# A seven-product gate tile in a two-block transformer kernel: where the value tile's weights are split, where two blocks of x are turned, and when the last weight pieces are rounded

**Trace summary.** How to read it: one execution, slowest core, us unless ns; L and a number is a source line. 1 busy time by engine, 2 the same in 40 slices (tenths; PEclk the granted TensorE clock), 3 DMA queues, 4 the chain that set the end, 5 groups by cost and what they waited for, 6 DMA issues and landing times.

```text
span 2668.1 us, 33130 instructions
## 1 busy us (share of the span) xinstructions
PE 2624.9 (98%) x13424; PEld 2234.2 (84%) x13424; DVE 1545.7 (58%) x2398; ACT 1077.6 (40%) x1782; POOL 555.2 (21%) x556
## 2 busy tenths in 40 slices
PE   9999999999999999999999999999999999999999
PEld 8888888888887788889988889888888888888887
DVE  7637547574757444357776555564646676664533
ACT  4334334242454222237653333342424685433322
POOL 0000010000021000025531222122322685322220
PEclk9999999999999999999999999999999999999999
DMA  5322225422232444453332232322323110332322
GB/s 161 123 99 79 95 79 190 153 95 95 90 100 82 123 89 104 102 103 105 102 111 95 79 111 87 107 91 80 123 82 99 46 33 32 95 101 78 122 63 79
DMA packets 276400, 259.05 MB, mean 97 GB/s; under 512 B 40324, under 2 KB 266647, under 8 KB 276247
## 3 DMA queue, kind: packets, MB, share of 16 engines
q1 hardware_dynamic: 276231, 256.93, 32.2%
q10 hardware_dynamic: 16, 0.00, 0.0%
HBM read 242.23 MB, written 14.68 MB: 96 GB/s over the span
## 4 chain that ended last, share of the span: by engine, by line
PE 87%; DVE 6%; ACT 3%; issue 3%; POOL 2%; POOLq 0%; ACTq 0%; DVEq 0%
PE bank L1470 25%; PE bank L1472 25%; PE bank L1471 25%; PE bank L1570 3%; PE bank L1571 2%; PE bank L1572 2%; DVE Wl L2274 1%; PE bank L1658 1%; POOL Wl L2880 0%; DVE Pl L2290 0%; PE bank L1722 0%; DVE Wl L2280 0%; ACT Ph L1972 0%; POOL TMP L2921 0%; DVE bank L2381 0%
## 5 line engine op out<-in xcount | busy, mean ns | idle before, releaser
L1470 PE MATMUL bank<-Hh,Wl 128*128 128x512 f32 x1752 | 688.7, 393 | 1.0 <-DVE Hl L2333 0.8
L1471 PE MATMUL bank<-Hl,Wh 128*128 128x512 f32 x1752 | 682.2, 389 | 0.0
L1472 PE MATMUL bank<-Hh,Wh 128*128 128x512 f32 x1752 | 682.2, 389 | 0.0
L2274 DVE TENSOR_TENSOR Wl<-RAW,Wh 128x1024 fp32r<-128x1024 f32 (+2 forms) x372 | 462.7, 1287 | 118.5 <-ACT Wh L1871 117.6
L1871 ACT ACTIVATE Wh<-RAW 128x1024 fp32r<-128x1024 f32 (+2 forms) x406 | 393.1, 1019 | 244.8 <-PE bank L1472 202.2
L1470 PE MATMUL bank<-Ph,Wl 128*128 128x512 f32 x1152 | 451.9, 392 | 0.8 <-DVE Wl L2274 0.5
L1472 PE MATMUL bank<-Ph,Wh 128*128 128x512 f32 x1152 | 448.6, 389 | 0.0
L1471 PE MATMUL bank<-Pl,Wh 128*128 128x512 f32 x1152 | 448.2, 389 | 0.0
L1470 PEld LDWEIGHTS bank<-Hh,Wl 128*128 128x128 f32 x1752 | 329.1, 188 | 71.3 <-issue 1.7
L1472 PEld LDWEIGHTS bank<-Hh,Wh 128*128 128x128 f32 x1752 | 328.9, 188 | 69.2
L1471 PEld LDWEIGHTS bank<-Hl,Wh 128*128 128x128 f32 x1752 | 329.2, 188 | 68.0 <-issue 1.7
(11 more groups left out here) (385 smaller groups left out, 3811.9 us busy)
## 6 DMA issues: line engine op xcount, KB each, us to landing
RAW<-in_ffn_wg SPq DMA_DIRECT2D x44, 1024.0 KB, 5.3
RAW<-in_ffn_wu SPq DMA_DIRECT2D x44, 1024.0 KB, 5.3
RAW<-in_ffn_wd SPq DMA_DIRECT2D x32, 1024.0 KB, 5.2
RAW<-in_w_up SPq DMA_DIRECT2D x22, 1024.0 KB, 5.1
RAW<-in_w_in SPq DMA_DIRECT2D x20, 1024.0 KB, 5.2
RAW<-in_ffn_wd SPq DMA_DIRECT2D x16, 768.0 KB, 4.4
bias_scratch<-M SPq DMA_DIRECT2D x16, 512.0 KB, 7.8
RAW<-in_w_down SPq DMA_DIRECT2D x8, 1024.0 KB, 5.2
```

The costliest lines, as they stand in the source:

```text
L1470: mm(o, ll, rh, start=start, stop=False)
L1471: mm(o, lh, rl, start=False, stop=False)
L1472: return mm(o, lh, rh, start=False, stop=stop)
L2274: tt(wflat(Wl, o + x, o + y), RAW[:, n % 2, x:y], f(wflat(Wh, o + x, o + y)), ALU.subtract).then_inc(*w_lo.up(*([("w_lo", n)] if i else [])))
```

**Timings so far.**

- three runs, not profiled: 2670.02, 2671.79 and 2673.57 us; median 2671.79 us
- the profiled execution: 2669.33 us, its span from first to last instruction 2668.1 us
- PE: 2624.9 us busy, 98% of the span, 13424 matmuls
- DVE, ACT, POOL: 1545.7 us (58%), 1077.6 us (40%), 555.2 us (21%)
- mean granted clock of PE: 0.996
- mean DMA rate: 97 GB/s

**Task.**

```python
def swiglu(h, wg, wu, wd):
    return (jax.nn.silu(h @ wg) * (h @ wu)) @ wd

for i in range(DEPTH_2):
    x = x + 0.5 * swiglu(rmsnorm_2(x, ffn_norm1[i]), ffn1_wg[i], ffn1_wu[i], ffn1_wd[i])
    ...                                  # attention, sliding window or latent
    x = x + 0.5 * swiglu(rmsnorm_2(x, ffn_norm2[i]), ffn2_wg[i], ffn2_wu[i], ffn2_wd[i])
```

**Change tried.** Three steps of `pair_seven` move. No instruction is added, removed or changed in size.

- The value tile's split, one step of two halves before `cp` 2, becomes two steps `split_half`. Half 0 stands behind `cp` 2, half 1 behind `cp` 3 and `c22`. The raw load that follows the split is listed behind half 1.
- The pieces 2 and 3 of the next gate tile (in a last pair the split of the second down tile) stand ahead of b0's scale in place of behind b1.
- `dense` is called for b0 and b1 without its `norm_step`; both are called behind b0. In the last third of s3 two jobs `x_turn` thus follow b0 and none follows b1. The step of b1 is listed behind silu and b0's `glu`; on PE, b1 comes where it came before, apart from the second turn.

```diff
             do("c11", n, t)
-            plain(n + 1)
             prod(n, 6)
             do("cp", n, 2, t)
+            do("split_half", n + 1, 0)
             prod(n, 5, 0, 2)
             prod(n, 7)
             do("cp", n, 3, t)
             prod(n, 5, 2, 4)
             do("c22", n, t)
+            do("split_half", n + 1, 1)
+            assert now["split"] == n + 1
+            now["split"] += 1
+            load()
...
             do("c12", n, t)
-            dense([bb[0]], nb, 8, "H")
             for m in range(2):
                 do("rm", n, m, t, now["norm"])
-            scale([bb[0]])
-            dense([bb[1]], nb, 8, "H", kw=1)
-            do("used", nb)
             if last_pair:
                 plain(n + 3)
             else:
                 feed(n + 2, 2, 3)
+            banks.take(bb[0])
+            do("dense", bb[0], nb, 0, 8, "H", keys, 0, 0, None)
+            norm_step()
+            norm_step()
+            scale([bb[0]])
             for m in range(2):
                 do("silu_f", n, m, t)
             finish(h, j, 0)
+            banks.take(bb[1])
+            do("dense", bb[1], nb, 0, 8, "H", keys, 0, 1, None)
+            do("used", nb)
             tails.append(lambda: finish(h, j, 1))
```

The new step, on ACT and on DVE:

```diff
+            elif kind == "split_half":          # ACT
+                n, i = s
+                x, y = halves(n)[i]
+                act.wait_ge(*at(("raw", n)))
+                for event in released(n, 0):
+                    act.wait_ge(*at(event))
+                o = col_w[n][0]
+                run(wflat(Wh, o + x, o + y), RAW[:, n % 2, x:y], ACT.Copy).then_inc(*w_hi.up(("w_hi", n, i)))
...
+            elif kind == "split_half":          # DVE
+                n, i = s
+                x, y = halves(n)[i]
+                dve.wait_ge(*at(("w_hi", n, i)))
+                o = col_w[n][0]
+                tt(wflat(Wl, o + x, o + y), RAW[:, n % 2, x:y], f(wflat(Wh, o + x, o + y)), ALU.subtract).then_inc(
+                    *w_lo.up(*([("w_lo", n)] if i else [])))
```

**Outcome.** The kernel now needs 0.84% less time.

The changed kernel takes 2648.06 us (median of six runs, 2647.2 to 2650.36) against 2671.71 us for the kernel before (six runs, 2666.1 to 2673.57): 23.65 us less, ratio 0.9916, 95% interval 0.9903 to 0.9928. The forecast was 2650 us. The profiled executions take 2647.2 and 2669.33 us, 22.1 us apart.

A forecast was written before the change was run, and what follows sets the result against it. PE, busy 98% of the span, bounds the kernel; only its waits and low clock can be won. 5.7 + 2.8 + 1.6 + 11.4 = 21.5 us gives 2647.8 profiled, 2650 us forecast with the 2.5 us median offset; range 2644 to 2660.

The forecast's parts named there:

- First pairs: First pairs of s1, s2, s3: `cp` 2 ahead of the halves starts 1.89 us earlier, 5.7 us in all.
- the ACT instruction that the prediction named: L1972, previous value block's product, waits 3.25 us for DVE; left alone, so 1.54 us per first pair stays.
- The clock there: First pairs of s2 and s3: granted clock no longer falls to 0.50, gaining 1.48 and 1.3 us, 2.8 us together.
- The row that the prediction argued from: Window 1229 to 1243: PE idle 3.6 of 14 us at clock 1.00, so a 1.5 us wait should not lower it.
- `c22`: Four pairs where PE waits for L2302: `c22` now precedes the second low half, gain 1.6 us, at most 2.5.
- The last third: Two late pairs of s3: both turns behind b0 free ACT during b1, gain 6.41 + 4.96 = 11.4 us.
- The late weights at nothing: Start of b0: value tile's low half 1 comes later but has 0.8 us to spare, so cost put at nothing.
- The rival of late weights beside POOL: Low halves of 2.3 us beside POOL's sums delay b0 0.8 us in 15 pairs: 2662 us, chance 0.09.
- The slower rival: Each low half waits out a slowed POOL instruction, 3.5 us; b0 3.1 us late, 15 pairs: 2697 us, chance 0.04.
- the drop around 2122 to 2133: 9.3 us of PE work at clock 0.50 there; up to half might be won, extending the forecast range downward.

The follow-up runs named there:

- the halves alone: Kernel before with only the value tile's split made two steps, half 0 behind `cp` 2 and half 1 behind `c22`: 2656.51 us, ratio 0.9942.
- the pieces put back: Changed kernel with pieces 2 and 3 moved back behind b1's `used`, silu and b0's `glu` following them: 2648.91 us, ratio 0.9915.
- both halves behind `c22`: Changed kernel with half 0 of the value tile moved down to half 1, behind `c22`: 2659.32 us, ratio 0.9955.
- the turns alone: Kernel before with only both `norm_step` calls moved behind b0: 2659.22 us, ratio 0.9948.
- the pieces alone: Kernel before with only pieces 2 and 3 (or the second down tile) moved ahead of b0: 2666.95 us over ten runs, ratio 0.9982.
- the split as before: Changed kernel with the whole split ahead of `cp` 2 again in the three first pairs only: 2655.39 us, ratio 0.9939.
- both versions with the tail moved: Changed kernel with the previous block's put-off steps behind half 1: in the three first pairs only 2643.07 us, in all 24 pairs 2642.52 us.

**Why the prediction came out as it did.**

**First pairs.** 1.89 us each for `cp` 2 was measured as 1.88 in s1, with no change of clock between the two executions. What is late next is the ACT instruction that the prediction named: 1.55 us stayed per pair, and moving the tail, of which it is ACT's only part, took that away.

**The clock there.** Forecast 2.8 us. Beyond the 1.88, s2 gained 1.49 and s3 1.30: 2.8 us. Four executions have the wait of 1.39 us (the kernel after, the halves alone, the pieces put back, both halves behind `c22`), and none of their twelve first pairs shows a drop. Four have 3.28 us (the kernel before, the turns alone, the pieces alone, the split as before), and there s2 and s3 dropped every time and s1 once. So in these pairs the drop goes with the longer wait, but its size varies: 3.4 us in seven of these nine drops, 6.8 us in the other two, and 2.8 us is the value of this one execution.

The row that the prediction argued from, 1229 to 1243 at a granted clock of 1.00, is one execution's too, and does not carry the argument. The same stretch and what follows it, with the halves alone:

```profile
1230.40:1244.78 14.38, 10.75 (x88) 10.11 (x88) 12.12 (x36) 13.35 (x37) 11.51 (x9) 1.00 0.32 80
1244.78:1248.19 3.41, 3.41 (x19) 3.41 (x17) 2.80 (x11) 2.79 (x10) 1.76 (x2) 0.50 1.06 373
```

PE was idle for as long as in the prediction's row, with no wait over 1.72 us in either, and here the clock fell behind it; with the turns alone it did too. That the first pairs were spared was right, but the row could not promise it, so there is some luck in this term.

**`c22`.** This term was mis-sized: 1.6 us forecast, 2.55 measured. The prediction took the sum of the waits' rows and named 2.5 us as the most. The pair with the 0.38 us wait, in the kernel before, first product, product 3 and b0:

```profile
1508.49 0.28 PE L1570 MATMUL bank<-Hh,Wl 128*128 128x256 f32 x1
...
1517.75 0.36 PE L1570 MATMUL bank<-Hh,WS 128*128 128x256 f32 x1 [0.38 <-DVE TMP L2302]
...
1519.26 0.40 PE L1470 MATMUL bank<-Hh,Wl 128*128 128x512 f32 x1
```

It takes 10.77 us and not 10.15, so the wait cost 0.62. The 0.24 us that the row leaves out are of the same kind as in the experiment with both halves behind `c22`: 0.28 - 0.12 = 0.16 us of overlap lost, and a slower start behind it. Start to start, as the prediction did for the first pairs and the late pairs, would have given the right number here too.

**The last third.** Forecast 11.4 us, measured 11.36, and the turns alone give it. The working was loose in one place that does not show in the sum: for the wait before product 7 it named the halves ahead of `cp` 2, as in the first pairs. That wait needs both the halves there and a late ACT: with the turns alone it is gone though the halves are where they were, and with the halves alone it falls to 0.34 us in one pair and to none in the other. Only the turns cure the wait before product 6 wholly.

**The late weights at nothing.** 0.8 us to spare was forecast from the rows, and 0.8 us is there (1558.63 against 1559.44). Half 0 behind `c22` uses it up and costs 11.3 us, so the cover is real and thin. The rival of late weights beside POOL failed twice: in the kernel after the sums are over before the halves begin, and where they are not, with the pieces put back, the longer half does not reach b0. The rival priced two halves of 2.3 us in a pair; with the pieces put back only half 0 was long, and no half 1 took over 1.33 us. The slower rival needed halves of 2.6 us; the longest of any run is 2.36.

**Sum and range.** 2647.8 us was forecast for the profiled execution, and 2647.2 came. `c22` gave 0.95 us more than forecast, and the stretches outside the table took 0.2 back. The step from there to the median added 2.5 us, since the profiled execution of before lay that far below its median; after, the gap was 0.9 us. That is most of the 1.9 us between 2650 and 2648.06. The lower part of the range allowed 4.6 us for the drop around 2122 to 2133, which was far too much, as the last section shows.

**What to carry to other kernels.**

Take the price of a wait from start to start of the bounding engine's instructions against an undisturbed stretch of the same work; the idle time in a wait's row leaves out the lost overlap, which can be more than half of the price when waits are short (0.27 of 0.48 us here). Where an in-order engine makes small copies that the bounding engine needs at once, put long work that is needed later behind them, and look for the one instruction ahead of them that itself waits for another engine: here most of the change's gain, and another 5 us behind it, lay in what stood ahead of copies of 0.4 us. Parts of a change that cure the same wait don't add up (31.5 us one by one, 23.65 together), so try each with the others in place before it is kept.

**What the runs showed of the hardware beside that.**

**A short wait costs more than it lasts.** About 0.15 to 0.27 us of PE come on top of the row's idle time: 0.15 us (3.28 in the row, 3.43 by starts, first pair of s1 before), 0.16 us (1.39 in the row, 1.55 by starts, first pair of s1 after), 0.24 (0.38 and 0.62, `c22`), 0.27 (0.21 and 0.48, b0 behind late weights).

**The clock behind equal waits is not equal.** Behind waits of 3.3 us at the same place in the program the granted clock stayed at 1.00 in three cases of twelve (all in s1) and fell to 0.50 for 3.4 us in seven and for 6.8 us in two, for a loss of none, 1.2 to 1.5, or 2.5 to 2.7 us. Why one or the other comes is left open.

**A low clock in the latent attention stage costs little.** In the latent stage the kernel before spent 10.2 us at 0.50; the run with both halves behind `c22` had a granted clock of 1.00 throughout. From the last pair ahead of that stage to the first pair behind it, the kernel before:

```profile
2019.29 0.28 PE L1570 MATMUL bank<-Hh,Wl 128*128 128x256 f32 x1
...
2356.91 0.28 PE L1570 MATMUL bank<-Hh,Wl 128*128 128x256 f32 x1
```

and with both halves behind `c22`:

```profile
2020.17 0.28 PE L1578 MATMUL bank<-Hh,Wl 128*128 128x256 f32 x1
...
2357.21 0.28 PE L1578 MATMUL bank<-Hh,Wl 128*128 128x256 f32 x1
```

337.62 against 337.04 us, of which the second holds 0.48 us of its own late b0: about 1.1 us for 10.2 us at half the clock. Three other executions had 10.2 us at 0.50 there (the turns alone and both versions with the tail moved), and took 337.53 to 337.59 us. Over all ten executions the stretch took 336.76 to 338.43 us, with none to 13.7 us of it at 0.50. At the place of the drop, with both halves behind `c22`:

```profile
2123.44:2133.68 10.24, 6.64 (x51) 6.30 (x52) 7.78 (x21) 8.99 (x29) 7.79 (x14) 1.00 0.26 99
```

PE was busy for 6.64 us of these 10.24 at 1.00, and for 9.26 at 0.50, so there was idle time that slower matmuls could fill. That this is why the drop costs so little is a reading of the two windows; no run tests it.
